# Banded attention: the scores of a pair of heads issued alternately, their banks freed behind the masking

**Profiler page.** One profiled execution on the slowest core, in us unless ns is written; L12 is line 12 of the kernel. 1 busy time (PEld: TensorE's weight loads), 2 busy tenths in 40 slices (PEclk: granted clock), 3 DMA queues, 4 the chain that ended last, 5 costly groups with the idle time before them and its releaser, 6 DMA issues.

```text
span 3126.0 us, 41508 instructions
## 1 busy us (share of the span) xinstructions
PE 2867.7 (92%) x18393; PEld 1980.2 (63%) x18393; DVE 1068.2 (34%) x1576; ACT 907.5 (29%) x1498; POOL 0.2 (0%) x4
## 2 busy tenths in 40 slices
PE   5997999999998899999899988899998987999998
PEld 3775878888776777888677666655444454544443
DVE  3446732233546853224253345400000145000002
ACT  3444432232444333222343453211000132110011
POOL 0000000000000000000000000000000000000000
PEclk8999999999999999999999999899999998999999
DMA  8235322223223342322462024479999943999997
GB/s 285 81 108 190 96 81 94 95 89 101 74 92 122 137 127 89 97 99 88 138 222 81 28 105 174 193 328 421 421 415 407 404 146 154 407 421 421 415 413 295
DMA packets 204435, 637.28 MB, mean 204 GB/s; under 512 B 12896, under 2 KB 110176, under 8 KB 157024
## 3 DMA queue, kind: packets, MB, share of 16 engines
q1 hardware_dynamic: 201120, 627.22, 52.7%
q10 hardware_dynamic: 3136, 7.40, 0.6%
HBM read 632.48 MB, written 2.10 MB: 203 GB/s over the span
## 4 chain that ended last, share of the span: by engine, by line
PE 61%; PEld 11%; DMA 11%; DVE 7%; ACT 5%; issue 4%; PEldq 1%; SPq 1%; ACTq 0%; DVEq 0%
PE ps L661 58%; PEld ps L661 11%; DMA ring<-in_w_exp_up 6%; DMA ring<-in_w_exp_gate 3%; PE ps L675 2%; DVE small L2824 1%; ACT h L1738 1%; ACT mix_halves L1741 1%; DMA ring<-in_ada_w 1%; PEldq L1184 1%; SPq L649 1%; DVE work L2492 0%; DVE ring_halves L2343 0%; DMA ring<-in_w_mod 0%; DVE small L3099 0%
## 5 line engine op out<-in xcount | busy, mean ns | idle before, releaser
L661 PE MATMUL ps<-mix_halves,work_halves 128*128 128x512 f32 (+1 forms) x1544 | 621.9, 403 | 44.7 <-DVE h_halves L2343 34.3
L661 PE MATMUL ps<-h_halves,work_halves 128*128 128x512 f32 (+1 forms) x1544 | 608.6, 394 | 4.4 <-DVE mix_halves L2343 2.5
L661 PE MATMUL ps<-mix_halves,ring_halves 128*128 128x512 f32 x1448 | 568.9, 393 | 0.0
L2343 DVE TENSOR_TENSOR ring_halves<-ring,work_halves 128x2048 fp32r<-128x2048 f32 (+2 forms) x125 | 252.6, 2021 | 550.8 <-ACT work_halves L1661 452.8
L661 PE MATMUL ps<-ring,work 128*64 128x512 f32 x1552 | 393.5, 597 | 37.7 <-DMA ring<-in_w_exp_up 26.9
L661 PEld LDWEIGHTS ps<-mix_halves,work_halves 128*128 128x128 f32 (+1 forms) x1544 | 290.8, 188 | 131.7 <-issue 49.2
L661 PEld LDWEIGHTS ps<-h_halves,work_halves 128*128 128x128 f32 (+1 forms) x1544 | 291.7, 189 | 72.7 <-issue 10.3
L661 PEld LDWEIGHTS ps<-mix_halves,ring_halves 128*128 128x128 f32 x1448 | 272.6, 188 | 60.9
L661 PEld LDWEIGHTS ps<-ring,work 128*64 128x64 f32 x1552 | 129.4, 137 | 249.9 <-issue 248.0
L1661 ACT ACTIVATE work_halves<-ring 128x2048 fp32r<-128x2048 f32 x102 | 188.2, 1845 | 336.6 <-PE ps L661 336.1
L661 PE MATMUL ps<-ring,proj 128*64 128x512 f32 (+1 forms) x1136 | 231.2, 546 | 2.4 <-issue 2.2
(11 more groups left out here) (401 smaller groups left out, 3264.5 us busy)
## 6 DMA issues: line engine op xcount, KB each, us to landing
ring<-in_w_exp_down SPq DMA_DIRECT2D x110, 1024.0 KB, 15.8
ring<-in_w_exp_gate SPq DMA_DIRECT2D x106, 1024.0 KB, 9.4
ring<-in_w_exp_up SPq DMA_DIRECT2D x88, 1024.0 KB, 13.8
ring<-in_ada_w SPq DMA_DIRECT2D x48, 1024.0 KB, 7.4
ring<-in_w_mod SPq DMA_DIRECT2D x48, 1024.0 KB, 7.4
ring<-in_w_in SPq DMA_DIRECT2D x22, 1024.0 KB, 5.3
ring<-in_w_gate SPq DMA_DIRECT2D x22, 1024.0 KB, 5.3
ring<-in_w_up SPq DMA_DIRECT2D x22, 1024.0 KB, 5.3
```

The source lines that it names most:

```text
L661: i = pe.matmul(o, lhsT, rhs, start=start, stop=stop, **kw)
L2343: to("lo", tt(rounded(v), v, rounded(hi), ALU.subtract))
```

**Old kernel.**

| | before |
|---|---|
| time, median of 3 (us) | 3129.29 |
| lowest to highest (us) | 3123.06 to 3130.57 |
| profiled execution: time / span (us) | 3127.74 / 3126.0 |
| TensorE matmuls (PE) busy | 2867.7 us, 92% |
| TensorE weight loads (PEld) busy | 1980.2 us, 63% |
| VectorE (DVE) busy | 1068.2 us, 34% |
| ScalarE (ACT) busy | 907.5 us, 29% |
| mean granted clock of TensorE | 0.969 |

**Computes.**

```python
SEQ = 512; HEAD_DIM = 64; A_Q_HEADS = 8; A_KV_HEADS = 2; WINDOW = 128

def sliding_window_attention(q, k, v, sinks):
    ...
    kb, vb = band(k), band(v)            # a block of 128 keys and the one before it
    scores = jnp.einsum('bnqhgd,bnkhd->bnhgqk', qb, kb).astype(jnp.float32) * (d ** -0.5)
    ...
    valid = (delta >= 0) & (delta < WINDOW) & (blk * WINDOW + kj - WINDOW >= 0)
    scores = jnp.where(valid[None, :, None, None], scores, -jnp.inf)
    m = jnp.maximum(scores.max(axis=-1, keepdims=True), sink)
    p = jnp.exp(scores - m)
    denom = p.sum(axis=-1, keepdims=True) + jnp.exp(sink - m)
    out = jnp.einsum('bnhgqk,bnkhd->bnqhgd', (p / denom).astype(v.dtype), vb)
```

**Modification.** On TensorE `scores` now takes a pair: for each block of 128 queries it issues the even head's product and then the odd head's. A pair's scores are issued behind `turns` of heads 0, 2 and 4, where a head's scores stood ahead of `output` and `turns` before. They wait for two signals of a new kind, `s_masked`, which VectorE gives when the mask has been added, in place of `smax`, which it gives when the maxima are done. VectorE's masking counts by `s_masked` in place of its own step counter, with the same wait behind it.

```diff
-                def scores(hd):
-                    q = slice(hd % 2 * 64, hd % 2 * 64 + 64)
-                    if hd >= 2:
-                        pe.wait_ge(*due("smax"))
+                def scores(pair):
+                    if pair:
+                        pe.wait_ge(*due("s_masked", 2))
                     for n in range(NT):
-                        mm(ps[:, hd % 2 * 2 + n // 2, n % 2 * 256:n % 2 * 256 + 256],
-                           proj[q, hd // 2, n * P:n * P + P], krep[q, hd // 4, n * P:n * P + 256],
-                           True, True, "score" if n == NT - 1 else None)
+                        for s in range(2):
+                            r = slice(s * 64, s * 64 + 64)
+                            mm(ps[:, s * 2 + n // 2, n % 2 * 256:n % 2 * 256 + 256],
+                               proj[r, pair, n * P:n * P + P], krep[r, pair // 2, n * P:n * P + 256],
+                               True, True, "score" if n == NT - 1 else None)
...
                 scores(0)
-                scores(1)
                 mod_turn(0, 6)
                 for hd in range(8):
-                    if hd < 6:
-                        scores(hd + 2)
                     if hd:
                         output(hd - 1)
                     turns(hd)
+                    if hd in (0, 2, 4):
+                        scores(hd // 2 + 1)
                 output(7)
-                due("smax", 2)
+                due("smax", 8)
+                due("s_masked", 2)
...
-                    link(tt(pr[:, 1:4, :], s[:, 1:4, :], table(first_t, "band").unsqueeze(1).to_broadcast([P, 3, 256]),
-                            ALU.add))
+                    to("s_masked", tt(pr[:, 1:4, :], s[:, 1:4, :], table(first_t, "band").unsqueeze(1).to_broadcast([P, 3, 256]),
+                                      ALU.add))
+                    dve.wait_ge(*due("s_masked"))
                     link(dve.tensor_reduce(stats[:, o:o + 4], pr, AX.X, ALU.max))
```

More of the change, by code:

```diff
@@ L225 @@
     "vt": "TensorE: v by tokens", "vt_sb": "ScalarE: in SBUF",
-    "score": "TensorE: a head's scores", "smax": "VectorE: masked, and their maxima", "pexp": "ScalarE: exponentials",
+    "score": "TensorE: a head's scores", "smax": "VectorE: masked, and their maxima", "s_masked": "VectorE: masked", "pexp": "ScalarE: exponentials",
     "w_mixed": "VectorE: a head's output by tokens, normalised", "probT": "TensorE: turned", "probT_sb": "ScalarE: in SBUF",
@@ L290 @@
 TAKES = {
-    "b_far": "b_v", "b_far_sb": "b_v_sb", "b_spread": "b_v_sb",
+    "s_masked": "g_yt", "b_far": "b_v", "b_far_sb": "b_v_sb", "b_spread": "b_v_sb",
     "gated": "b_z",
```

**Forecast.** The prediction took a ring of waits over two heads to bound band attention; 1.7 us for each later pair plus 0 to 1.5 us for the first gave 7 to 10 us in two layers: 3138 us, 8 in 10 between 3130 and 3147.

**Effect.** Change in run time: +0.58%.

| | before | after |
|---|---|---|
| time, median (us) | 3126.48 (4 runs) | 3144.94 (4 runs) |
| lowest to highest (us) | 3123.06 to 3130.57 | 3141.80 to 3149.19 |
| ratio, 95% interval | | 1.0058 [1.0041, 1.0075] |
| profiled execution: time / span (us) | 3127.74 / 3126.0 | 3149.19 / 3147.3 |

The kernel became 18.5 us slower, 0.58%. The direction and the range held (3130 to 3147 us was forecast), but the likeliest time, 3138 us, allowed for half of the loss only, and the outcome given the best chance, a time within 0.3%, did not come.

What follows compares the result with a forecast made beforehand.

Steps and rivals of the forecast that it cites:

- the outcome given the best chance: Whole kernel: a time within 0.3% of before, chance 0.49; slower by over 0.3% had 0.44, faster by over 0.3% 0.07.
- the ring of waits: Band attention: waits through three engines, returning after two heads, 8.87 us, bound the stage although TensorE looks full.
- the lower clock: TensorE: an idler engine might be granted a lower clock, making the time worse than forecast; no size was given.
- the forecast's sum: Two heads of band attention: 1.13 + 2.84 + 2.17 + 1.06 + 1.67 us, from turns to turns, 8.87 us.
- the 0.3 us by which the scores held the output up: Old order on TensorE: scores delayed the output by some 0.3 us, taken off the 2.0 us added per later pair.
- The rival: Band attention: TensorE's own work is the limit, each of six pairs saves 2.0 us, 3117 us; no separate chance given.
- That products in the two row halves overlap: Scores on TensorE: alternating products overlap, so a pair takes about 2.0 us in place of 4.0.
- lengthen the even heads' ring by 1.7 us: Band attention: the next even head's masking waits for the pair's scores, adding 1.7 us for each later pair.
- the first pair's share: First of three pairs in a layer: partly hidden in the filling of the pipeline, put at 0 to 1.5 us.
- That the earlier signal gains nothing: Signal behind VectorE's masking: gains nothing, since two heads' masking is long done when the pair's scores are issued.
- The sum: Both attention layers: 3.5 to 5 us lost in each, 7 to 10 us together, nothing behind taking it up, 3138 us.

**Why the prediction was right in direction and half the size.**

The main cause of the slowdown is the place of the even heads' scores. Behind the turns they stand in the ring of waits that the even heads go through (turns, mask, exponentials, copy, output, turns), and that costs twice: directly, and through TensorE's clock, which fell behind the longer waits of TensorE. With the alternation undone and the scores still behind the turns the kernel took 3138.81 us; with the even heads' scores then put back ahead of an output and the turns, and the new signal kept, it took 3127.99 us, the time of before (ratio 1.0003 [0.9993, 1.0013]). The 6.1 us from 3138.81 to the 3144.94 us of the change itself came with the alternation, but there the intervals overlap. The parts, from the two attention stages (first mask to last output, both layers together):

| | old order | new order | new less old |
|---|---|---|---|
| at a granted clock of 1.00 throughout (products whose sums nobody reads added in TensorE's waits) | 79.31 us | 87.30 us | 8.0 us |
| as timed without them | 84.86 us | 105.28 us | 20.4 us |
| lost to the lower clock | 5.6 us | 18.0 us | 12.4 us |

Each number of the table is from one profiled execution, and that of the new order without the added products is the slowest of its four. By the medians the two kernels are 18.5 us apart, which with the same 8.0 us leaves 10.5 us to the clock. With the added products they are 7.6 us apart (3128.79 and 3121.21 us).

- *That a ring of waits over two heads bounds the stage, and not TensorE's work*: right for what happened, too simple for the old order. TensorE had no idle time between 215 and 235 us of the old span, and its own row of work (scores, output and turns of two heads) took the 9.10 us of a turn. The ring alone, by the forecast's sum, takes 8.87 us, and 8.86 us are seen behind the last scores. So the two limits lay 0.2 us apart, which the forecast had as the 0.3 us by which the scores held the output up, and less work on TensorE could win back that much in a turn and not 2.0 us. The rival, that each pair would save 2.0 us and the time would be 3117 us, did not come: with the scores behind the turns alternation took 0.96 us of TensorE's time out of every pair, and the kernel took 3144.94 us for 3138.81 with the pair's heads in turn.
- *That products in the two row halves overlap*: right, though the row it was read from (64 records of 64 columns in 1.16 us) had nothing beside it to compare with, and its products alternate between output halves too. A pair takes 2.00 us alternated, 2.96 us in turn. It did not matter for the time: an even head's mask began 2.13 us behind the beginning of its scores either way at the full clock. The Trainium skill ("TensorE: Matmul & The Clock Gate", section "Part 3: Packing small matmuls — row/col tiling") says that products in different tiles of the array run at the same time; the trace agrees, 2.00 us for 2.96.
- *That a pair's scores behind the turns lengthen the even heads' ring by 1.7 us*: right. At the full clock it turned in 10.83 us, from one even head's mask to the next, for 9.10 us. With the first pair's share (forecast 0 to 1.5 us, 0.5 us by the difference of 4.0 and twice 1.73 us) that makes 4.0 us a layer; 3.5 to 5 had been forecast.
- *That the earlier signal gains nothing*: right. With the signal kept and the scores in their old order the kernel took 3127.99 us, the time of before.
- *The sum*: here the step failed. It priced the lower clock at nothing and named it only as something by which the time might get worse. It was the larger term, 12.4 of 20.4 us (10.5 of 18.5 by the medians). That the time still fell into the range, 2 us below its upper end, is owed to the range's width and not to the sum. What the forecast overlooked follows from its own ring: if the ring grows by 1.7 us and TensorE's work shrinks by 2 us, TensorE waits longer in every turn, in one piece of 3.3 to 3.6 us ahead of the outputs of heads 1, 3 and 5. Behind such waits the granted clock fell, to its lower level (0.50) throughout the output of head 5 and the turns of head 6 in the first layer. Outputs took up to 3.36 us for 1.83 there, turns 1.91 us for 1.04, both links of the ring, and a turn of it 12.44 us for 10.83. Mean clocks in the two stages: 0.88 and 0.96 before, 0.83 and 0.75 after. With products that nobody reads put into four waits of each layer, the new order took 3128.79 us instead of 3144.94.

The Trainium skill (the same page, section "HAM oscillation — how this bites in real kernels") describes a kernel whose TensorE falls back to the lower clock in every wait for a transfer between two bursts of products. The traces here agree, with waits for other engines in place of transfers: the stages' clock was 0.83 and 0.75, and 1.00 in both once four waits of each were filled.

Three things stay open. Why the second layer lost more to the clock than the first after the change (10.9 and 7.1 us), and the old order less (1.7 and 3.9 us), no run tells. How much of the clock's 12.4 us belongs to the scores' place and how much to the alternation, which takes work off TensorE, is not told apart. And a version that alternates a pair's heads without putting them into the ring was not tried; by the rows of the old order (9.10 us for 8.87) it could win some 0.2 us in a turn, an estimate that leaves the clock out.

**What to carry to other kernels.**

Before work is moved on an engine that looks full, follow the ring of waits through all engines: here the scores, issued early beside the others' work, cost 0.2 us in a turn, and nearly all of their time (1.7 of 2.0 us) more once they stood right ahead of what waited for them. A TensorE that gets less to do in such a ring is not idle for free: here its waits grew to 3.3 to 3.6 us in one piece and its clock fell. The price is read from the same instructions at either clock (here 1.83 and 3.36 us) and belongs in the sum.

**What the runs showed of the hardware.**

Products whose sums nobody reads paid for themselves: one product of 128 x 128 by 128 x 512 in each of four waits of a layer, about 1.0 us each, made the old order faster by 0.16% (ratio 0.9984 [0.9973, 0.9995]), with the clock at 1.00 in stages that had 0.88 and 0.96. And products of the two row halves gain on each other even when they are not alternated: four products of one half alone took 1.99 us, four of one and then four of the other 2.96 us, less than twice as long; why, no run here shows.
